# The last feed forward of a hybrid layer: seven half-size products for gate and up, hidden values through DRAM, down as a phase of its own

## The diff under test

`feed_forward` still does the first feed forward; the last one is a function of its own. Gate and up go through 22 rounds, one for each block of 128 features. In a round the weights are a two by two matrix (gate and up by the two halves of the model width), and the normed tokens another (the two halves of the width by two halves of 528 tokens). Their product is formed by seven half-size products instead of eight (Strassen's scheme in Winograd's form): four sums of weights (`end_sums`, `form`) and four of tokens (`form_t1` to `form_t4`) are made first, and what comes out is combined in PSUM and by VectorE. A half of 528 tokens is two lanes of 264 columns. All sums are split into hi and lo in turn. The two first rounds take the first and the second quarter of the tokens for two feature blocks at once; the others take one block.

The hidden values of a block, 128 by 1056, are stored to DRAM. Down is a second phase: 12 blocks of work (half of the features, chunk, half of the outputs), each of 11 steps in which four outputs are added up in PSUM; weights and hidden values are loaded and split for it. Because the tokens are scaled in place, `merge` stores the residual `xT` to DRAM, and it is loaded again as `x2` at the start of down. The output is turned and stored in half rows of 256 KB through four buffers.

```diff
+HALF_T = T // 2
+LANE = HALF_T // 2
+PLACE_OF = (0, 1, 3, 4, 5, 2, 6)
+SET = 7 * 512
...
+    DEPTH = NFF // 2
+    RING = 13
+    Q = KD // 2
...
+        quads = {"b11": xT[:, 0:Q, 0:HALF_T], "b21": xT[:, Q:KD, 0:HALF_T], "b12": xT[:, 0:Q, HALF_T:T], "b22": xT[:, Q:KD, HALF_T:T]}
...
+        side_plain = [quads["b11"], quads["b21"], quads["b11"], t2_plain, quads["b12"], quads["b21"], quads["b22"]]
...
+        def rounds(engine, body):
...
+            for r in range(4):
+                body(r, r % 2)
+            with engine.Fori(2, NFF // 2 - 1) as i:
+                body(2 * i, 0, i)
+                body(2 * i + 1, 1, i)
+            body(NFF - 2, 0)
...
+        def bank(n, r_parity, lane):
+            return {0: 2 * r_parity, 1: 2 * r_parity, 2: 6, 3: 4, 4: 4, 5: 4, 6: 6}[n] + lane
+        def psum(n, parity, lane):
+            return acc[:, bank(n, parity, lane), 0:LANE]
+        def block_of(r, parity, lane):
+            return lane if isinstance(r, int) and r < 2 else parity
+        def quarter_of(r, lane):
+            return r if isinstance(r, int) and r < 2 else lane
...
+        blocks = [(h, c, g) for h in range(2) for c in range(NCH) for g in range(2)]
...
+            def store(f, made, parity, dynamic=False):
+                sp.wait_ge(hidden_made, made)
+                dst = hidden[DynSlice(f, 1)].rearrange("a p t -> (a p) t")
+                sp.dma_start(dst, stage[:, parity, :]).then_inc(hidden_stored[parity], 16)
...
+            def load_down(j):
+                if j < SLOTS_B:
+                    sp.wait_ge(done[freed_by[j]], 2 * NFF)
+                else:
+                    wait_for_step(sp, 5, j - SLOTS_B)
+                if j >= 4:
+                    sp.wait_ge(d_hi_done, j - 3)
+                sp.dma_start(unit_plain[j % SLOTS_B], wd[j]).then_inc(down_in[j % 4], 16)
...
+            def load_hidden(q):
+                h, c, k = q // (NCH * DEPTH), q // DEPTH % NCH, q % DEPTH
+                if q >= RING:
+                    p = q - RING
+                    wait_for_step(sp, 2 * (p // DEPTH) + 1, p % DEPTH)
+                elif q % RING == 9:
+                    sp.wait_ge(done[6], 2 * NFF)
+                else:
+                    sp.wait_ge(done[6], 2 * (NFF - 1))
+                if q >= 4:
+                    sp.wait_ge(v_hi_done, q - 3)
+                at, w = CHUNK[c]
+                sp.dma_start(hidden_plain(q, w), hidden[h * DEPTH + k][:, at:at + w]).then_inc(hidden_in[q % 4], 16)
...
+            for k in range(6):
+                load_down(k)
+            for k in range(2):
+                load_hidden(k)
+            store(NFF - 1, 4 * NFF, 1)
+            for k in range(DEPTH):
+                if k >= 2:
+                    load_hidden(k)
+                if k + 6 < SLOTS_B:
+                    load_down(k + 6)
+                if k == 2:
+                    sp.wait_ge(done[6], 2 * NFF)
+                    sp.wait_ge(hidden_stored[1], 16 * (NFF // 2))
+                    for d in range(KD):
+                        sp.dma_start(x2(d), x_kept[:, d, :]).then_inc(x_in, 16)
...
+            def low(f, parity):
+                base = 4 * (f - 2)
+                for n, (place, count, src) in enumerate(((0, 2, raw[:, 0, :]), (3, 2, end.waiting(parity, 3, 2)),
+                                                         (5, 2, end.waiting(parity, 5, 2)), (2, 1, raw[:, 1, 512:UNIT]))):
+                    pool.wait_ge(w_hi_done, base + n + 1)
+                    if n == 1:
+                        pool.wait_ge(formed, base + 4)
+                    nc.gpsimd.tensor_tensor(end.low(parity, place, count), src, end.high(parity, place, count), ALU.subtract
...
+            for j in range(NFF):
+                pool.wait_ge(d_hi_done, j + 1)
+                nc.gpsimd.tensor_tensor(unit_lo[j % SLOTS_B], unit_plain[j % SLOTS_B], unit_hi[j % SLOTS_B], ALU.subtract
+                                        ).then_inc(d_lo_done, 1)
...
+            def keep_p0(r, parity):
+                for lane in range(2):
+                    act.wait_ge(done[0], 2 * r + lane + 1)
+                    nc.scalar.activation(kept[:, parity, lane, :], psum(0, parity, lane), ACT.Copy).then_inc(p0_kept, 1)
...
+            def gate2(r):
+                for lane in range(2):
+                    act.wait_ge(gate2_made, 2 * r + lane + 1)
+                    nc.scalar.activation(sum2[:, lane, :], sum2[:, lane, :], ACT.Silu).then_inc(gate2_done, 1)
...
+            def hidden_high(q):
+                w = CHUNK[q // DEPTH % NCH][1]
+                act.wait_ge(hidden_in[q % 4], 16 * (q // 4 + 1))
+                nc.scalar.activation(hidden_hi(q, w), hidden_plain(q, w), ACT.Copy).then_inc(v_hi_done, 1)
...
+            def scale(q, which):
...
+                r = (root1, root2)[which // 2][:, q * LANE:(q + 1) * LANE]
+                for k in range(Q):
+                    last = nc.vector.scalar_tensor_tensor(x[:, k, :], x[:, k, :], end.gain[:, k0 + k:k0 + k + 1], r,
+                                                          ALU.mult, ALU.mult)
+                last.then_inc(scaled, 1)
...
+            def side_low(q, n):
...
+                nc.vector.tensor_tensor(quarter(side_lo[n], q), quarter(side_plain[n], q), quarter(side_hi[n], q), ALU.subtract
...
+            def form_t1(q):
...
+                nc.vector.tensor_tensor(b11, quarter(quads["b12"], q), b11, ALU.subtract).then_inc(t1_made, 1)
...
+            def form_t2(q):
...
+                nc.vector.tensor_tensor(quarter(t2_plain, q), quarter(quads["b22"], q), quarter(quads["b11"], q), ALU.subtract
+                                        ).then_inc(t2_made, 1)
...
+            def form_t4(q):
...
+                nc.vector.tensor_tensor(b21, b21, quarter(t2_plain, q), ALU.subtract).then_inc(t4_made, 1)
...
+            def take_sum2(r, parity, lane):
...
+                nc.vector.tensor_tensor(sum2[:, lane, :], psum(3, parity, lane), kept[:, parity, lane, :], ALU.add
+                                        ).then_inc(sum2_made, 1)
+            def take_sum3(r, parity, lane):
...
+                nc.vector.tensor_tensor(sum3[:, lane, :], psum(4, parity, lane), kept[:, parity, lane, :], ALU.add
+                                        ).then_inc(sum3_made, 1)
+            def up2(r, parity, lane):
...
+                nc.vector.tensor_tensor(sum3[:, lane, :], psum(2, parity, lane), sum3[:, lane, :], ALU.add).then_inc(up2_made, 1)
+            def up1(r, parity, i=None):
+                for lane in range(2):
+                    dve.wait_ge(done[5], 2 * r + lane + 1)
+                    k = kept[:, parity, lane, :]
+                    nc.vector.tensor_tensor(k, psum(5, parity, lane), k, ALU.add).then_inc(up1_made, 1)
...
+                    if lane == 0 and not (isinstance(r, int) and r < 2):
...
+                                            kept[:, parity, lane, :], ALU.mult).then_inc(hidden_made, 1)
+            def gate2(r, parity):
+                for lane in range(2):
+                    dve.wait_ge(done[6], 2 * r + lane + 1)
+                    nc.vector.tensor_tensor(sum2[:, lane, :], psum(6, parity, lane), sum2[:, lane, :], ALU.add
+                                            ).then_inc(gate2_made, 1)
+                for lane in range(2):
...
+                                            sum3[:, lane, :], ALU.mult).then_inc(hidden_made, 1)
...
+            def add_down(n):
+                h, c, g = blocks[n]
...
+                for d in range(4):
+                    dve.wait_ge(down_done, 4 * n + d + 1)
+                    if n < 2 and d == 0:
+                        dve.wait_ge(x_in, 16 * KD)
+                    x = x2(4 * g + d)[:, at:at + w]
+                    nc.vector.scalar_tensor_tensor(x, acc[:, 4 * g + d, 0:w], 0.5, x, ALU.mult, ALU.add).then_inc(down_added, 1)
...
+            def product(r, parity, n, lane):
...
+                place = PLACE_OF[n]
+                hi, lo = end.high(f, place), end.low(f, place)
+                for k in range(Q):
+                    w = slice(k * P, (k + 1) * P)
+                    x_hi, x_lo = quarter(side_hi[n], q)[:, k, :], quarter(side_lo[n], q)[:, k, :]
+                    out = psum(n, parity, lane)
+                    fresh = n in (0, 2, 3) and k == 0
+                    nc.tensor.matmul(out, hi[:, w], x_hi, start=fresh, stop=False, skip_group_check=True)
+                    nc.tensor.matmul(out, hi[:, w], x_lo, start=False, stop=False, skip_group_check=True)
+                    last = nc.tensor.matmul(out, lo[:, w], x_hi, start=False, stop=(k == Q - 1), skip_group_check=True)
+                last.then_inc(done[n], 1)
...
+            idle_products(nc, acc[:, 7, 0:P], ident, 28)
...
+            def body(r, parity, i=None):
+                for n in range(7):
+                    for lane in range(2):
+                        product(r, parity, n, lane)
+            rounds(pe, body)
+            def down_block(n):
```

(127 more changed lines are left out.)

480 lines of the change are left out of this document (477 added, 3 removed).

## The program it belongs to

```python
def _rms_norm(x, g):
    xf = x.astype(F32)
    y = xf * lax.rsqrt(jnp.mean(xf * xf, axis=-1, keepdims=True) + NORM_EPS)
    return (y * g.astype(F32)).astype(x.dtype)

def _swiglu(x, w_gate, w_up, w_down):
    return (jax.nn.silu(x @ w_gate) * (x @ w_up)) @ w_down

def _layer(x, pos, ...):
    b, t, _ = x.shape
    x = x + 0.5 * _swiglu(_rms_norm(x, ffn1_norm), ffn1_w_gate, ffn1_w_up, ffn1_w_down)
    ...
    x = x + merged @ w_out
    x = x + 0.5 * _swiglu(_rms_norm(x, ffn2_norm), ffn2_w_gate, ffn2_w_up, ffn2_w_down)
    return x, k, v, ki, S
```

## Where the time went without the edit

| kernel before | |
|---|---|
| median of 3 runs | 2871.17 us (2867.52 to 2875.76) |
| span of the profiled execution | 2870.2 us |
| TensorE matmul (PE) busy | 2785.1 us, 97% |
| TensorE weight load (PEld) busy | 2687.0 us, 94% |
| VectorE (DVE) busy | 1382.6 us, 48% |
| ScalarE (ACT) busy | 713.6 us, 25% |
| GpSimd (POOL) busy | 576.5 us, 20% |
| DMA traffic | 212.96 MB, 74 GB/s over the span |

### Profiler output for the unedited kernel

One profiled execution on the slowest core, in us unless ns is written; L12 is line 12 of the kernel. 1 busy time (PEld: TensorE's weight loads), 2 busy tenths in 40 slices (PEclk: granted clock), 3 DMA queues, 4 the chain that ended last, 5 costly groups with the idle time before them and its releaser, 6 DMA issues. The chain is left out here.

```text
span 2870.2 us, 49741 instructions
## 1 busy us (share of the span) xinstructions
PE 2785.1 (97%) x19075; PEld 2687.0 (94%) x19075; DVE 1382.6 (48%) x2975; ACT 713.6 (25%) x1384; POOL 576.5 (20%) x391
## 2 busy tenths in 40 slices
PE   8999999999989998999989989989999999999998
PEld 8999999999989996999977878879999999999998
DVE  6323333333467727999924657656363333222323
ACT  5111111111333325222213556521231111111111
POOL 0222222222210012222232222321222222222220
PEclk9999999999999999999999999989999999999999
DMA  4111111111132230333355153254111111111101
GB/s 135 45 44 44 44 51 52 52 51 37 37 126 72 86 98 23 97 128 121 114 136 149 43 173 101 64 155 122 52 59 51 45 44 44 44 48 53 45 22 61
DMA packets 242070, 212.96 MB, mean 74 GB/s; under 512 B 27442, under 2 KB 219602, under 8 KB 241810
## 3 DMA queue, kind: packets, MB, share of 16 engines
q1 hardware_dynamic: 231634, 180.78, 21.3%
q10 hardware_dynamic: 6336, 18.88, 1.7%
q0 software_dynamic: 3968, 11.54, 1.5%
HBM read 167.94 MB, written 43.21 MB: 74 GB/s over the span
## 5 line engine op out<-in xcount | busy, mean ns | idle before, releaser
L639 DVE TENSOR_TENSOR ff_prod<-ff_silu,ff_gu 128x384 f32<-128x384 f32 x132 | 68.7, 521 | 796.3 <-ACT ff_silu L424 796.2
L97 PE MATMUL ff_gu<-front_hhi,over_whi 128*128 128x384 f32 (+1 forms) x1056 | 339.9, 322 | 1.0 <-DVE front_hlo L583 0.7
L99 PE MATMUL ff_gu<-front_hhi,over_wlo 128*128 128x384 f32 (+1 forms) x1056 | 338.7, 321 | 0.0
L97 PE MATMUL ff_gu<-rear_hhi,rear_branches 128*128 128x384 f32 (+1 forms) x1056 | 338.6, 321 | 0.0
L98 PE MATMUL ff_gu<-front_hlo,over_whi 128*128 128x384 f32 (+1 forms) x1056 | 338.6, 321 | 0.0
L98 PE MATMUL ff_gu<-rear_hlo,rear_branches 128*128 128x384 f32 (+1 forms) x1056 | 338.5, 321 | 0.0
L99 PE MATMUL ff_gu<-rear_hhi,rear_branches 128*128 128x384 f32 (+1 forms) x1056 | 338.5, 321 | 0.0
L424 ACT ACTIVATE ff_silu<-ff_gu 128x384 f32<-128x384 f32 x132 | 61.3, 465 | 859.7 <-PE ff_gu L99 859.6
L325 POOL TENSOR_TENSOR over_wlo<-over_hand,over_whi 128x1024 fp32r<-128x1024 f32 x62 | 149.2, 2427 | 578.0 <-ACT over_whi L419 577.5
L325 POOL TENSOR_TENSOR rear_branches<-ff_raw,rear_branches 128x1024 fp32r<-128x1024 f32 x62 | 149.7, 2433 | 571.3 <-ACT rear_branches L419 571.3
L97 PE MATMUL sel_proj<-front_hhi,proj_sel_whi 128*128 128x384 f32 (+1 forms) x672 | 215.5, 321 | 0.8 <-PEq L69 0.8
(11 more groups left out here) (422 smaller groups left out, 6535.3 us busy)
## 6 DMA issues: line engine op xcount, KB each, us to landing
scratch_feat<-sel_stage ACTq DMA_DIRECT2D x32, 528.0 KB, 2.7
proj_sel_raw<-in_w_in SPq DMA_DIRECT2D x28, 512.0 KB, 3.7
over_hand<-in_ffn_w_gate SPq DMA_DIRECT2D x22, 512.0 KB, 3.7
over_hand<-in_ffn_w_up SPq DMA_DIRECT2D x22, 512.0 KB, 3.7
over_hand<-in_ffn_w_down SPq DMA_DIRECT2D x22, 512.0 KB, 3.6
ff_raw<-in_ffn_w_down SPq DMA_DIRECT2D x22, 512.0 KB, 3.3
ff_raw<-in_ffn_w_gate SPq DMA_DIRECT2D x20, 512.0 KB, 3.9
ff_raw<-in_ffn_w_up SPq DMA_DIRECT2D x20, 512.0 KB, 3.9
```

Of the source, the lines that this page charges most:

```text
L97: nc.tensor.matmul(out, w_hi, x_hi, start=first, stop=False)
L99: return nc.tensor.matmul(out, w_lo, x_hi, start=False, stop=last)
L639: nc.vector.tensor_tensor(prod[:, 0:w], act_out[:, b, 0:w], gu[:, b, 1, 0:w], ALU.mult).then_inc(prod_done, 1)
```

## Expected

TensorE was taken to bound the last feed forward, with full steady windows at a granted clock of 1.00. The terms -57 + 3 + 16 - 6 = -44 us gave 2827 us, range 2808 to 2847.

## Measured

Change in run time: +1.4%.

The kernel with the change takes 2910.43 us (median of four runs, 2909.21 to 2917.05); the kernel before, on the same chip, 2871.26 us (2867.52 to 2875.76). The ratio is 1.0141, with a 95% interval of 1.0125 to 1.0156: slower by 1.4%, where 1.5% faster was forecast. The profiled execution took 2909.6 us, with a span of 2907.9 us.

A forecast was written before the change was run, and what follows sets the result against it.

The forecast's parts named there:

- The gain: Gate and up: products of 264 columns start every 0.1213 us, so 22 rounds take 448 us, 57 us less.
- The rounds stay full: Gate and up, per round: GpSimd's 8.5 us and VectorE's some 8 us should keep TensorE full; no loss counted.
- The way to slower that was named: Gate and up: bank-to-bank sums and longer weight preparation cost 3 us in 22 rounds, 66 us, ending at 2893; slower 0.03.
- The start: Start of gate and up: first products outrun VectorE's scaling, combining and splitting of quarters, +3 us.
- Between the phases: Between gate/up and down: residual reloads, 4.3 MB at 283 GB/s, 15 us; +16 us with the clock's recovery.
- The end: Kernel's end: half rows replace whole ones, giving back 6 of TensorE's 9.3 us idle in the last 30.4 us.

## Afterwards

### Why the prediction was wrong

The prediction was 2827 us, 44 us faster; the kernel took 2910 us, 39 us slower. The main cause is in the rounds of gate and up: each common round took 22.3 us where its products need 20.4, 43 us in all, because the weights' load was issued behind the store of the hidden block, so that VectorE's sums of the weights, one of them stretched by 1.5 us beside a split of GpSimd, ended later than TensorE needed what stands behind them. About 8 of the 43 us are four rounds in which TensorE's clock was also halved for a while. With the load issued ahead of the store, and nothing else changed, the kernel took 2870.4 us, rounds of 20.4 us, and the same time as before the change (ratio 0.9993, 0.9982 to 1.0004).

- **The gain was right.** It was said that a product of 264 columns starts every 0.121 us, and that 22 rounds of 168 are 57 us less than the eight half products. A round without waits took 20.4 us, and 22 of them are 56.8 us less than 505.1. (By the working given, 2.95 us over 17 products of 384 columns leave 0.1313 us for one of 288 and not 0.1317; the products' own starts show 0.1317, so the forecast kept the right figure.) TensorE's busy time did fall, by 33 us.
- **The rounds stay full: the step that failed.** A wait in the common round was put at nothing. It was argued from sums of busy time: 8.5 us of GpSimd and some 8 us of VectorE in a round of 20.4. The measured 8.4 and 9.5 us agree, and say nothing of when the work is done. SyncE could not issue the load of the next weights before VectorE had finished the last hidden block, 1.6 us into the next round; the load landed some 9 us into it; the four sums, 4.1 us, stood ahead of a sum that TensorE needed in the middle of the round (`take_sum2`). That made 18 of the 19 rounds from round 3 on 1.9 us longer or more.
- **GpSimd beside VectorE was left out.** A sum of two SBUF operands took VectorE 2.2 us while GpSimd was splitting, and 0.69 us without it. With GpSimd's split merely held back until the sums were made, and the load still late, rounds took about 20.8 us and the kernel 2880.0 us. With the sums moved behind the sum that TensorE needs, it took 2905.3 us: GpSimd's splits now met VectorE's next products, stretched them from 0.43 to 2.4 us, and TensorE waited as long as before. So the wait took the late load and the stretched sum together: without the stretching 0.4 us of 1.9 were left, and with the load early VectorE had 7.2 us to spare in each round, more than the 1.5 us of stretching. The Trainium skill, page SBUF — State Buffer, section Who interferes with whom, says that a VectorE instruction with two SBUF inputs contends with a GpSimd instruction that reads SBUF, and that the one issued later waits for the whole of the other. The trace agrees: each of the 19 stretched sums had started after a split of 2.4 us and ended 0.55 us after it, and VectorE's sums of 264 columns with one operand in PSUM took 419 to 434 ns in the common rounds of every run.
- **The way to slower that was named** had two parts, the sums that pass from PSUM bank to bank and the weights' longer preparation, with 3 us a round, 66 us in all. The first part didn't come: with the load ahead of the store the same chain ran without a wait, in 388 us for 19 rounds. The second did come, by the order of the load and not by the length of the work, with 1.9 us a round; it was given a chance of 0.03.
- **The start was mis-sized: 3 us forecast, 19.0 measured** (1.6 before the first product, 17.4 in rounds 0 and 1). VectorE was busy for 26.5 of 31.7 us in round 0 and 22.6 of 26.5 in round 1: scaling, the token sums and their remainders take VectorE longer than the 20.4 us of products that they feed. The forecast gave two of the prices and never added them up against the products of two rounds. TensorE's three long waits there are 12.6 us (6.0, 4.5 and 2.1), and the granted clock, 0.89 and 0.94 in the mean of the two rounds, makes an estimated 5 us. One remainder, of 1.26 us elsewhere, took 3.47 us beside a GpSimd subtraction of 3.49 us.
- **Round 2 was not in the forecast: 11.5 us.** The load of the fourth block's weights waits for splits that are made in round 2 itself, so VectorE's sums, ahead of `take_sum2`, wait for the load, and TensorE waits 9.6 us. With the sums behind in that round alone (and two other orders changed), round 2 took 20.4 us and round 3 27.2, 6.8 more than its products: 4.7 of the 11.5 us were won, and the rest moved on.
- **Between the phases 16 us were forecast, and 20.6 measured** (a gap of 5.0, and a first block of down of 38.6 for 23.0 us). The sum was near by luck; its reason, 15 us of reloading the residual at 283 GB/s, was only partly right. With the residual reloaded last the block took 31.0 us, so the reload held up 7.6 us and not 15; the DMA engines moved 400 GB/s there, not 283. TensorE's clock is the larger part: granted 0.76 in the mean of the 38.6 us, which makes an estimated 9.3 us, beside 7.0 us of waits for the remainders of hidden blocks.
- **The end gave back 0.3 us, not 6.** From the last product to the end it took 11.1 us before and 10.8 after. The half rows did their part: in the kernel before, the copies of the last rows waited 2.3 us for a buffer that was being stored, which the kernel after does nowhere at its end, and the last row landed 7.9 us after the last product before and 5.0 after. But the program ends with GpSimd clearing semaphores, 39 of them in 2.5 us before and 76 in 5.2 us after, and that took 2.7 of the 3.0 us back.

With the load ahead of the store, the residual last and round 2's sums behind, the kernel took 2859.8 us, 0.5% faster than before (ratio 0.9948, 0.9929 to 0.9967). The span's part from `merge` to the end was then 15.3 us shorter than before, of 44 forecast; of the rest the start with round 3 holds about 23 us (19.0 and 6.8, less the 3 forecast) and the end 6.

**The clock.** In the kernel after, some rounds (24.0 to 24.8 us) show a mean granted clock of 0.93, which is a stretch of 3.4 us in each at 1.2 GHz in place of 2.4. These rounds took 1.7 to 2.5 us more than their neighbours of 22.3, and there were four of them, about 8 us. With the earlier load, where TensorE has no waits from round 3 on, rounds 3 to 21 all ran at the full clock. But waits alone don't bring the stretches: with the weight sums moved behind, TensorE waited up to 1.7 us in each of 18 rounds and none of them ran at the lower clock. What parts the two cases stays open.

### What to carry to other kernels

A queue that is issued in program order is a dependency. Ask for each load what stands ahead of it, a store above all, and when that can be done; and ask for each sum which later sum it holds up. Busy shares of 40% don't show that an engine is in time.

When one engine's work is moved, look at whom it meets: the weight sums, moved behind the sum that TensorE waits for, ended that wait and made another of the same size. And when a change saves work on the bottleneck and time is lost, compare a round with the sum of its products before doubting the products.

### What the runs showed of the hardware

VectorE's work is stretched when it and GpSimd both read two operands from SBUF: VectorE's product of 128x264 from 425 to 2400 ns in the mean (with the weight sums moved behind), its remainder of 128x384 from 553 to 2467 ns. GpSimd's split of 128x1024, 2.4 us elsewhere, took 2.65 us beside those remainders. The profile counts the stretched time as busy, not as a wait, so only the mean of one against its usual one tells of it: here L1426 with the sums moved behind, and an operation that reads PSUM for comparison.

```profile
L1426 DVE TENSOR_TENSOR ff_stage<-ff_gate_kept,rear_plain 128x264 f32<-128x264 f32 x34 | 80.3, 2400 | 0.0
...
L1408 DVE TENSOR_TENSOR rear_plain<-ff_acc,rear_plain 128x264 f32<-128x264 f32 x36 | 15.6, 434 | 37.0 <-PE ff_acc L1621 37.0
```

Loads of 192 to 528 KB from DRAM, queued together by SyncE, moved 400 GB/s at a full DMA share (with the residual reloaded last), where the kernel before had shown 283 at a share of 0.82.
